# Latent attention in absorbed form: scores from the kv latents, four packed units of 99 rows in place of six heads

**Profiler page.** How to read it: one execution, slowest core, us unless ns; L and a number is a source line. 1 busy time by engine, 2 the same in 40 slices (tenths; PEclk the granted TensorE clock), 3 DMA queues, 4 the chain that set the end, 5 groups by cost and what they waited for, 6 DMA issues and landing times.

```text
span 1262.1 us, 16760 instructions; the slowest of 8 cores (1243.2 to 1262.1 us)
## 1 busy us (share of the span) xinstructions
PE 1120.6 (89%) x5902; PEld 742.7 (59%) x5902; DVE 685.0 (54%) x871; ACT 476.9 (38%) x630; POOL 67.3 (5%) x107
## 2 busy tenths in 40 slices
PE   3777789999999899999998998897999999999776
PEld 1311267888888799999872645664555555553112
DVE  0330096656566546665326225687989999871000
ACT  2300172233322222223213114566887888860000
POOL 3000040000001001011010000000000000000000
PEclk9898989999999999999996899798999999999998
DMA  8799928978989898996085121799999999999995
GB/s 263 237 325 309 328 71 280 291 227 262 299 255 309 288 307 270 302 320 210 6 291 200 26 113 55 213 333 332 333 329 330 325 337 325 333 331 333 323 336 204
DMA packets 85170, 333.19 MB, mean 264 GB/s; under 512 B 9400, under 2 KB 13340, under 8 KB 76702
## 3 DMA queue, kind: packets, MB, share of 16 engines
q1 hardware_dynamic: 66768, 241.25, 57.8%
q0 software_dynamic: 12800, 83.00, 20.7%
q10 hardware_dynamic: 5520, 7.87, 1.7%
HBM read 323.69 MB, written 8.39 MB: 263 GB/s over the span
## 4 chain that ended last, share of the span: by engine, by line
PE 60%; DMA 18%; DVE 9%; issue 5%; ACT 4%; SPq 3%; DVEq 0%; POOL 0%; ACTq 0%; POOLq 0%
PE ps L841 16%; PE ps L616 13%; PE ps L582 6%; DMA ada_ring<-in_ada_rest 6%; DMA weight_ring<-in_stream 6%; PE ps L489 3%; PE ps L583 3%; PE ps L593 3%; DVE ffn_work L1438 3%; DMA normed<-in_xT 3%; DMA late_ring<-in_stream 3%; SPq L430 3%; PE ps L888 2%; DVE weight_low L1401 2%; PE ps L525 2%
## 5 line engine op out<-in xcount | busy, mean ns | idle before, releaser
L1242 DVE SCALAR_TENSOR_TENSOR ada_ring<-ada_ring,cond_rows 128x2048 f32<-128x2048 f32 x64 | 146.6, 2290 | 92.1 <-DMA ada_ring<-in_ada_rest 92.0
L841 PE MATMUL ps<-weight_high,ffn_in_high 128*66 128x512 f32 x352 | 140.4, 399 | 21.4 <-DVE weight_low L1401 14.8
L903 ACT ACTIVATE projection_high<-weight_ring 128x1024 fp32r<-128x1024 f32 x86 | 90.2, 1057 | 177.9 <-PE ps L616 88.1
L616 PE MATMUL ps<-projection_high,normed_high 128*128 128x256 f32 x480 | 135.9, 283 | 3.8 <-DVE projection_low L1219 3.8
L841 PE MATMUL ps<-weight_low,ffn_in_high 128*66 128x512 f32 x352 | 139.2, 395 | 0.0
L841 PE MATMUL ps<-weight_high,ffn_in_low 128*66 128x512 f32 x352 | 138.9, 395 | 0.0
L616 PE MATMUL ps<-projection_high,normed_low 128*128 128x256 f32 x480 | 135.3, 282 | 0.0
L616 PE MATMUL ps<-projection_low,normed_high 128*128 128x256 f32 x480 | 135.3, 282 | 0.0
L1219 DVE TENSOR_TENSOR projection_low<-weight_ring,projection_high 128x1024 fp32r<-128x1024 f32 x86 | 104.4, 1221 | 37.2 <-ACT projection_high L903 37.2
L1401 DVE TENSOR_TENSOR weight_low<-late_ring,weight_high 128x1024 fp32r<-128x1024 f32 x86 | 101.9, 1221 | 7.0 <-ACT weight_high L903 5.9
L903 ACT ACTIVATE weight_high<-late_ring 128x1024 fp32r<-128x1024 f32 x86 | 89.4, 1061 | 17.0 <-PE ps L841 16.7
(11 more groups left out here) (272 smaller groups left out, 1880.9 us busy)
## 6 DMA issues: line engine op xcount, KB each, us to landing
weight_ring<-in_stream SPq DMA_DIRECT2D x220, 512.0 KB, 8.3
ada_ring<-in_ada_rest POOLq DMA_DIRECT2D x64, 1024.0 KB, 8.9
late_ring<-in_stream SPq DMA_DIRECT2D x122, 512.0 KB, 14.9
spare_ring<-in_stream SPq DMA_DIRECT2D x39, 512.0 KB, 13.7
probs_ring<-in_stream SPq DMA_DIRECT2D x39, 512.0 KB, 15.0
hidden_ring<-in_stream SPq DMA_DIRECT2D x26, 512.0 KB, 14.3
normed<-in_xT SPq DMA_DIRECT2D x4, 1672.0 KB, 29.2
keys<-key_stage ACTq DMA_DIRECT2D x10, 384.0 KB, 8.8
```

The costliest lines, as they stand in the source:

```text
L616: ins = mm(ps[:, b + i // 2, (i % 2) * VW:(i % 2 + 1) * VW], xt[:, k, c0:c0 + P], wt[:, kk, :], start=(k == 0 and n == 0 and i % 2 == 0), ...
L841: ins = mm(ps[0:EXT, u % 2, :], t[:, k, :], w[:, kk, :], start=(k == 0 and i == 0), stop=(k == KT - 1 and i == 2))
L903: return nc.scalar.activation(to, frm, func, scale=scale, **more)
L1242: stt(ada_ring[:, t % 2, :], ada_ring[:, t % 2, :], 1.0, cond[:, :], ALU.mult, ALU.mult, accum_out=ada_sums[:, t:t + 1]).then_inc(ada_ok, 1)
```

**Old kernel.**

- median of 3 runs: 1257.08 us (1254.68 to 1261.11)
- the profiled execution's own time: 1263.98 us
- its span on the slowest core (core 0): 1262.1 us
- spans of the eight cores: 1243.2 to 1262.1 us
- PE, DVE, ACT busy: 1120.6, 685.0, 476.9 us
- DMA: 333.19 MB, 264 GB/s over the span
- chain that ended last: PE 60%, DMA 18%, DVE 9%, issue 5%, ACT 4%

**Computes.**

```
q   = (rmsnorm(q_lat) @ w_uq).reshape(B, S, 6, 128 + 64)       # q_nope, q_rope
c_kv = rmsnorm(kv_lat)                                         # 768 tokens x 256
k_nope = (c_kv @ w_uk).reshape(B, S, 6, 128)
v      = (c_kv @ w_uv).reshape(B, S, 6, 128)
k = concat(k_nope, rope(k_rope) for every head)
p = softmax(q @ k^T * 192 ** -0.5)                             # over 768 keys
out_h = p_h @ v_h
```

**Change tried.** The keys and values of MLA are no longer made. In their place:

- `w_uk` is laid out by (nope feature, head, latent) and loaded behind w_uq. In the decay rows, ahead of row 5, 12 matmuls turn the queries of each head into the space of the latents (`latent_queries`, 2 x 128 latents by 6 x 66 rows). Ahead of rows 6 and 7, 12 transposes bring the kv latents by tokens (`kv_by_token`). ACT copies both out of PSUM between its exponentials.
- The 6 x 66 rows of all heads are cut into 4 units of 99 rows. The scores of a unit are three `over_tokens`: two halves of the latents and the rope part.
- The transposed probabilities of the four units go into one tile (`mla_turned`). `mix_latents` multiplies them with the latents of all heads together: 12 matmuls of 396 columns. `mla_heads` takes these through `w_uv`: 12 matmuls of 66 columns, and one copy to `mix`.
- The scores of units 4 and 5 stand in the mLSTM part; those of the first two NA heads among the MLA units; `mix_latents` behind the last MLA unit, `mla_heads` in the first NA unit.
- SP's slots: three wait for the rope queries' matmuls, three for the scores of the last MLA unit, four for `mla_heads`, then as before.

```diff
-UNITS = [... + [("mla", h) for h in range(MLA_H)] + ...]
+UNITS = [... + [("mla", h) for h in range(PACKS)] + ...]         # PACKS = 4, PACK = 99
...
+                elif n == T_OUT + RING:  sp.wait_ge(q_done, 1)
+                elif n == T_OUT + RING + 3:  sp.wait_ge(s_done, ML_H + PACKS)
+                elif n == T_OUT + RING + 6:  sp.wait_ge(mla_done, 1)
...
+            pool.dma_start(w_uk[:, :, :], A["w_uk"]).then_inc(uq_ld, 16)         # behind w_uq
...
+                if w == 5:
+                    for k in range(N_KV):
+                        for h in range(MLA_H):
+                            ins = mm(ps[:, 6 + k, h * EXT:(h + 1) * EXT], w_uk[:, h, k * P:(k + 1) * P], qn[:, h, :], ...)
+                if w == 6:
+                    pe.wait_ge(qa_ok, 2)
+                    keys_by_token(0, 6)
+                    keys_by_token(1, 7)
+                if w == 7:
+                    pe.wait_ge(kvt_ok, 1)
+                    keys_by_token(2, 6)
...
-                    over_tokens(b, qn[:, h, :], kn[:, h, :], True, False, EXT)
-                    ins = over_tokens(b, qr[:, h, :], krg[0:ROPE, :], False, True, EXT)
+                    for k in range(N_KV):
+                        over_tokens(b, qa[:, k, rows_h], kvl[:, k, :], k == 0, False, PACK)
+                    ins = over_tokens(b, qr...[:, rows_h], krg[0:ROPE, :], False, True, PACK)
...
+            def mix_latents():
+                pe.wait_ge(t_ok, ML_H + PACKS)
+                for k in range(N_KV):
+                    for i in range(KEYT):
+                        ins = mm(ps[:, 6 + k, 0:MLA_H * EXT], kvt[:, i, k * P:(k + 1) * P], pt[:, i, :], ...)
+            def mla_heads():
+                pe.wait_ge(z_ok, N_KV)
+                for h in range(MLA_H):
+                    for k in range(N_KV):
+                        ins = mm(ps[:, 6, at_h], w_uv[:, k, h * MLA_V:(h + 1) * MLA_V], zt[:, k, at_h], ...)
...
             for u in range(ML_H):
                 turn(u)
-                if u + 2 < ML_H:
-                    scores(u + 2)
+                scores(u + 2)
                 mixed(u)
-                if u + 2 >= ML_H and u + 1 < ML_H:
-                    mla_keys(0)
-                    mla_keys(1)
-            for h in range(2, MLA_H):
-                mla_keys(h)
-            mla_values()
-            scores(ML_H)
-            scores(ML_H + 1)
-            for u in range(ML_H, U):
+            for u in range(ML_H, ML_H + PACKS):
+                turn(u)
+                scores(u + 2)
+            mix_latents()
+            for u in range(ML_H + PACKS, U):
                 turn(u)
                 if u + 2 < U:
                     scores(u + 2)
+                if u == ML_H + PACKS:
+                    mla_heads()
                 mixed(u)
```

More of the change, by code:

```diff
@@ L123 @@
 assert SPLIT_D >= NA_H and SPLIT_B == 3
+PACKS = 4
+PACK = MLA_H * EXT // PACKS
+assert PACK * PACKS == MLA_H * EXT and PACK <= P and 3 * PACK <= 512
 MIX_EARLY = 2 * MLA_H
@@ L128 @@
 LAG = SPLIT_B - 1
-UNITS = [("ml", h) for h in range(ML_H)] + [("mla", h) for h in range(MLA_H)] + [("na", h) for h in range(NA_H)]
+UNITS = [("ml", h) for h in range(ML_H)] + [("mla", h) for h in range(PACKS)] + [("na", h) for h in range(NA_H)]
 BYTES = 4
@@ L768, in mla_values @@
[L768 to L775, removed]
+            def mix_latents():
+                pe.wait_ge(t_ok, ML_H + PACKS)
+                pe.wait_ge(kvt_ok, 2)
+                pe.wait_ge(o_dve, 2)
+                for k in range(N_KV):
+                    for i in range(KEYT):
+                        ins = mm(ps[:, 6 + k, 0:MLA_H * EXT], kvt[:, i, k * P:(k + 1) * P], pt[:, i, :], start=(i == 0), stop=(i == KEYT - 1))
+                    ins.then_inc(z_done, 1)
@@ L776, in mla_values @@
+            def mla_heads():
+                pe.wait_ge(z_ok, N_KV)
+                pe.wait_ge(mla_ld, 16)
+                for h in range(MLA_H):
+                    at_h = slice(h * EXT, (h + 1) * EXT)
                     for k in range(N_KV):
[L777 to L779 removed]
@@ L780, in mla_values @@
-                    ins.then_inc(vm_done, 1)
+                        ins = mm(ps[:, 6, at_h], w_uv[:, k, h * MLA_V:(h + 1) * MLA_V], zt[:, k, at_h], start=(k == 0), stop=(k == N_KV - 1))
+                ins.then_inc(mla_done, 1)
             scores(0)
@@ L1048, in _ @@
                 go(W[:, w, :], W[:, w, :], ACT.Exp, ml_negmax[:, w:w + 1]).then_inc(w_ok, 1)
+                if w == 3:
+                    act.wait_ge(qa_done, 1)
+                    for k in range(N_KV):
+                        go(qa[:, k, :], ps[:, 6 + k, 0:MLA_H * EXT], ACT.Copy).then_inc(qa_ok, 1)
+                if w == 4:
+                    act.wait_ge(kvt_done, 2)
+                    for i in range(3):
+                        act.wait_ge(val_st[i], 16 * N_VAL)
+                    go(kvt[:, 0:4, :], ps[:, 6:8, :].rearrange("p b (i c) -> p (b i) c", c=KV_LORA), ACT.Copy).then_inc(kvt_ok, 1)
+                if w == 5:
+                    act.wait_ge(kvt_done, 3)
+                    go(kvt[:, 4:6, :], ps[:, 6, :].rearrange("p (i c) -> p i c", c=KV_LORA), ACT.Copy).then_inc(kvt_ok, 1)
             act.wait_ge(em_in, 1)
@@ L1077, in take @@
                 act.wait_ge(t_done, u + 1)
-                if u >= 2:
+                if kind == "mla":
+                    both = ps[:, 4:6, 0:3 * PACK].rearrange("p b (i c) -> p b i c", c=PACK)
+                    for s in range(2):
+                        ins = go(pt[:, 3 * s:3 * s + 3, h * PACK:(h + 1) * PACK], both[:, s, :, :], ACT.Copy)
+                    ins.then_inc(t_ok, 1)
+                    return
+                if kind == "na":
+                    act.wait_ge(av_done, max(ML_H, ML_H + h - 1))
+                elif u >= 2:
                     act.wait_ge(av_done, u - 1)
@@ L1083, in give @@
                 kind, h = UNITS[u]
[L1084 to L1090, removed]
+                if kind == "na":
+                    act.wait_ge(av_done, ML_H + h + 1)
+                    go(mix[:, 2 * MLA_H + h, :], ps[:, 6 + u % 2, 0:EXT], ACT.Copy).then_inc(o_act, 1)
             for u in range(ML_H):
-                if u == ML_H - 1:
-                    keys(0)
-                    keys(1)
                 take(u)
-            for h in range(2, MLA_H):
-                keys(h)
             exps(ML_H)
@@ L1102, in _ @@
                     exps(u + 1)
+                if u == ML_H + PACKS:
+                    for k in range(N_KV):
+                        act.wait_ge(z_done, k + 1)
+                        go(zt[:, k, :], ps[:, 6 + k, 0:MLA_H * EXT], ACT.Copy).then_inc(z_ok, 1)
                 take(u)
+                if u == ML_H + PACKS:
+                    act.wait_ge(mla_done, 1)
+                    go(mix[:, 0:MLA_H, :].rearrange("p h t -> p (h t)"), ps[:, 6, 0:MLA_H * EXT], ACT.Copy).then_inc(mla_ok, 1)
                 give(u)
@@ L1368, in _ @@
                        og[:, 3 * i:3 * i + 3, :], ALU.mult).then_inc(o_dve, 1)
-            for i in range(KEYT):
-                dve.wait_ge(vm_done, i + 1)
-                nc.vector.tensor_copy(vm[:, i, :], bank2(2 * (i % 2))).then_inc(vm_ok, 1)
             def maxima(u):
```

108 lines of the change are left out of this document (60 added, 48 removed).

**Forecast.** The weight stream, whose rear part starts at attention's last product, was taken to bound the kernel. MLA block -28.4, decay rows +4 and clock +4 gave -20.4 us: 1236.7 from the median 1257.08, range 1227 to 1249.

**Effect.** New time over old: 0.9867, so faster.

The changed kernel takes 1242.84 us, the median of four runs (1241.39 to 1244.67). The kernel before, run beside it, had 1254.68, 1257.08 and 1261.11. Runs in which the cores of one die show a lower clock and the time is some per cent longer are left out (1332.78 of the kernel before; further on 1354.39 of it, 1325.30 and 1332.47 of e5, 1310.58 of e8). The ratio is 0.9867, with a 95% interval of 0.9833 to 0.9901: faster by 1.3%, by 14.2 us on the medians. The forecast was 1236.7, 20.4 us less. The range 1227 to 1249 held the time, but the forecast itself was 6 us too low.

What follows compares the result with a forecast made beforehand.

Steps and rivals of the forecast that it cites:

- Read the change from attention's end: Attention's last product starts the rear weight stream; whatever the change moves there, the kernel's end moves equally.
- the 460: Time from attention's last product to the span's end: 460 us, the same on every core and unchanged.
- The block, -28.4: MLA block, end of mixed(1) to first NA product: 48.3 us against 76.7, so 28.4 us less.
- The clock behind the new wait, +4: PE idles 4.0 us before the first MLA probabilities; the clock may drop behind it, costing 4 us.
- The decay rows, +4: Added query matmuls and transposes lengthen the decay rows by 4 us, with ends of -1 and +8.
- Unchanged stages, 0: Parts of attention outside the priced ones, such as the three NA heads, run as before; no term in the sum.
- Loads, 0: w_uk lands by 642.4, before PE wants it at 647.04; early weight slots don't delay ml_values: no cost.
- Base: The -20.4 us gives 1243.6 on the profiled execution, which was 6.9 above the median, and 1236.7 on median 1257.08.
- A: Rival: queries lift the clock in the decay rows and the new wait doesn't drop it; -28.9, 1228 us; chance 0.14.
- B: Rival: the clock drops at the new wait and stays at half through mla_heads; 1252 us; chance 0.09.
- C: Rival: half clock from the mLSTM scores to the end of attention makes it slower; 1272 us; chance 0.03.
- D: Rival: the gain doesn't reach the end, since something else starts the weight stream; 1257 us; chance 0.04.

Runs made afterwards that it cites:

- e5: Changed kernel with the 12 query matmuls in the decay rows issued twice (24); 1250.91 us.
- e8: Changed kernel with query matmuls, kv transposes, DVE's first MLA softmax and ACT's last MLA copy all moved; 1227.61 us, ratio 0.972 to the kernel before.
- e6: Changed kernel with one of three partial products of the FFN's up projection left out; 1243.93 us.
- e4: Changed kernel with ACT's copy of the last MLA unit's probabilities ahead of the first NA exponential; single run, 1250.93 us.
- e3: Changed kernel with DVE's first MLA maximum and weights ahead of the gating of mLSTM's second half; single run, 1248.33 us.
- e2: Changed kernel with only the 12 query matmuls moved from the decay rows behind the first mLSTM scores; single run, 1243.46 us.
- e1: Changed kernel with query matmuls and 12 kv transposes moved out of the decay rows into later waits; 1240.86 us, ratio 0.977 to the kernel before.

**Why the prediction came out as it did, step by step.**

- **Read the change from attention's end.** Held within a run: 457.0 to 460.1 us stand behind it on the eight cores of after, 458.1 to 460.5 in e8, 457.3 to 462.3 in e6 with less PE work. Between runs the 460 is no constant: it goes with the stream's rate, up to 465.0 in the mean of e4.
- **The block, -28.4.** Held within 1 us. It measured -25.8 with the clock's loss of 1.8 to 1.9 in it, so about -27.6 without. The wait was 3.99 (forecast 4.0), `mix_latents` 8.05 from its start to that of turn(8) (8.0), the heads 2.79 (2.5). `mix_latents` came 752.63 - 730.00 = 22.6 behind mixed(3), where 20.7 was forecast; that is the clock's loss: in e3 it comes 746.36 - 729.59 = 16.8 behind, without the wait of 4.0.
- **The clock behind the new wait, +4.** Right in kind, too large: +1.8. The price was taken from core 0 against core 3, a whole stage with several waits in it; e3 measures this one alone.
- **The decay rows, +4: the step that failed.** They cost +8.6. What I had put at the upper end of the range was what happened: 5.39 for the queries and 1.97 + 1.11 for the transposes, 8.5 at half clock. I had taken the middle, since the queries might lift the clock behind them. The window at 672 and e5 show that they don't. The window that I had quoted for before showed PE busy 2.00 of 2.00 at 0.50: work without gaps stood at half clock already there, and the row nearest to the new work said +8.
- **Unchanged stages, 0.** They moved by +0.6 (S0 to M1) and +1.6 (NA0 to AV), with the clock. Single cores lay from 14.63 to 18.53 in NA0 to AV already before. On core 0 of after the window at the last product but one reads 0.50:

```profile
776.00:778.00 2.00, 1.53 (x7) 1.56 (x8) 0.93 (x3) 0.22 (x1) 0.00 (x0) 0.50 0.53 182
```

- **Loads, 0.** Held: none of PE's waits from Q to AV in after is for a load. w_uk landed at 629.75 + 13.6 = 643.35 on core 0 (forecast at most 642.4), and PE started at 648.41; in e5 core 0 waited 0.37 for it.
- **Base.** -20.4 was forecast and the two profiled executions differ by 1263.98 - 1243.48 = 20.5, but that agreement is luck: the one of before stood 6.9 above its median, its slowest core 4.8 above the mean of the eight in Q to AV. The mean of eight cores gives -14.9.
- **Rivals.** A (1228) needed the queries to lift the clock and the wait not to drop it: the rows stayed at 0.50, and it dropped. B and C (1252, 1272) needed the half clock to stay after the wait: it was back by `mix_latents`. D fell with the time: attention's 14.9 us arrived at the end as 14.2.

With 8.6 and 1.8 in place of 4 and 4 the sum is -18.0; the two unchanged stages take 2.2 of it and the block 0.8, which leaves about -15. The two misses of the clock, 4.6 us too little in the rows and 2.2 too much behind the wait, went against each other, which was luck too.

What stays open: what lowers the clock in the decay rows, and what decides whether the NA part falls to half clock on a core. e4 has NA0 to AV at 15.40, after at 17.69, e2 at 17.87, and none of them edits that stage. In the mLSTM part a filled wait kept the clock up on most cores, but not on all.

**What to carry to other kernels.**

Price work that is moved by the clock of the place where it goes, read from the rows there. In the decay rows 10.5 us of matmuls without a gap stayed at half clock and cost twice, while behind the wait of 3.99 us the clock was back at 1.00 in the window from 738 us on, 4 us later: that work comes without gaps was no safe reason to expect the full clock. A wait that PE has anyway is the place for it: the same 12 matmuls cost 5.3 us in one place and nothing one stage later. Where an engine stands between two customers, first serve the one that someone waits for: one gating moved on DVE and one pair of copies on ACT gave 5.9 and 1.8 us of the stage.

**What of the hardware was not expected.**

- 48 records of fp32 matmuls, 66 columns each, ran 10.51 us without a gap at a granted 0.50; the same 24 took 5.39 at 0.50 and 2.79 at 1.00.
- In after a wait of 3.99 us was followed by a drop of the clock on all eight cores, at nearly the same price of 1.8 us, where a wait of 3.6 had been on core 0 and not on core 3. Behind waits of 2.3 to 2.4 us in e1 it dropped on six cores of eight.
- On core 0 of after the clock fell from 1.00 to 0.50 between 664 and 668 us while PE was busy all the time.
- In the FFN, PE with 16% less busy time was granted 0.93 in place of 1.00 in the windows shown, and the DMA moved the same.
